# The first memory's key and value products on whole fp32 operands

**Profiler page.** The page is one execution under the profiler, slowest core; times in us unless marked ns, Lnnn a source line. Parts: engine busy times, 40 slices in busy tenths (PEclk is TensorE's granted clock), DMA queues, the critical chain, the costliest instruction groups (busy, mean ns, idle before and its releaser), DMA issues.

```text
span 2658.1 us, 34590 instructions
## 1 busy us (share of the span) xinstructions
PE 2621.4 (99%) x14268; PEld 2258.8 (85%) x14268; DVE 1769.6 (67%) x2122; ACT 1236.4 (47%) x1689; POOL 13.1 (0%) x26
## 2 busy tenths in 40 slices
PE   8999999999999999999999999999999999999998
PEld 7899888888889988888888888888889898899987
DVE  7875797767566776666665544456676658766765
ACT  6445644443445433443433344445354545545654
POOL 0000000000000000000000000000000000000000
PEclk9999999999999999999999999999999999999999
DMA  9996717888687376477766555565656557654343
GB/s 353 359 374 224 272 53 262 309 284 291 217 271 154 119 271 229 158 254 253 248 229 227 198 190 190 189 200 181 190 169 199 176 178 235 217 181 137 102 159 127
DMA packets 335409, 573.53 MB, mean 216 GB/s; under 512 B 22415, under 2 KB 100551, under 8 KB 333976
## 3 DMA queue, kind: packets, MB, share of 16 engines
q1 hardware_dynamic: 332450, 560.45, 62.4%
q0 software_dynamic: 2368, 10.77, 1.2%
q10 hardware_dynamic: 438, 0.15, 0.0%
HBM read 567.11 MB, written 4.21 MB: 215 GB/s over the span
## 4 chain that ended last, share of the span: by engine, by line
PE 93%; DVE 4%; ACT 2%; issue 1%; DMA 1%; SPq 0%; ACTq 0%; DVEq 0%
PE tile_ps L1052 85%; PE misc_ps L1052 6%; DVE w_lo L2236 1%; PE misc_ps L1434 1%; PE misc_ps L1274 1%; ACT w_hi L1686 1%; DMA w_raw<-in_w_mem_kv 1%; PE misc_ps L1538 0%; PE misc_ps L1171 0%; DVE w_guest L2236 0%; ACT mem_t L1927 0%; DVE probs_t L2348 0%; DVE o_hi L2549 0%; DVE o_lo L2550 0%; DVE ada_beside L2328 0%
## 5 line engine op out<-in xcount | busy, mean ns | idle before, releaser
L2236 DVE TENSOR_TENSOR w_lo<-w_raw,w_hi 128x1024 fp32r<-128x1024 f32 x840 | 991.2, 1221 | 713.2 <-ACT w_hi L1686 710.3
L1686 ACT ACTIVATE w_hi<-w_raw 128x1024 fp32r<-128x1024 f32 x840 | 842.8, 1051 | 1083.0 <-PE tile_ps L1052 1039.7
L1052 PE MATMUL tile_ps<-w_hi,h_both 128*128 128x512 f32 x3008 | 818.8, 391 | 2.6 <-DVE w_lo L2236 1.6
L1052 PEld LDWEIGHTS tile_ps<-w_hi,h_both 128*128 128x128 f32 x3008 | 561.2, 188 | 122.5 <-issue 6.4
L1052 PE MATMUL tile_ps<-h_both,w_hi 128*128 128x256 f32 (+1 forms) x2624 | 493.4, 313 | 6.2 <-DVE w_lo L2236 3.5
L1052 PE MATMUL tile_ps<-w_lo,h_both 128*128 128x512 f32 x1504 | 464.2, 389 | 0.0
L1052 PEld LDWEIGHTS tile_ps<-h_both,w_hi 128*128 128x128 f32 x2624 | 360.5, 193 | 9.0 <-DVE w_lo L2236 4.9
L1052 PEld LDWEIGHTS tile_ps<-w_lo,h_both 128*128 128x128 f32 x1504 | 282.3, 188 | 59.0
L1052 PE MATMUL tile_ps<-h_both,w_lo 128*128 128x256 f32 x1632 | 290.2, 282 | 0.0
L1052 PEld LDWEIGHTS tile_ps<-h_both,w_lo 128*128 128x128 f32 x1632 | 260.1, 191 | 28.4
L1052 PE MATMUL tile_ps<-w_hi,o_hi 128*128 128x512 f32 x512 | 161.1, 394 | 1.3 <-DVE w_lo L2236 1.3
(11 more groups left out here) (408 smaller groups left out, 2122.6 us busy)
## 6 DMA issues: line engine op xcount, KB each, us to landing
w_raw<-in_w_in SPq DMA_DIRECT2D x88, 1024.0 KB, 5.0
w_raw<-in_ffn_w_in SPq DMA_DIRECT2D x88, 1024.0 KB, 4.9
w_raw<-in_ada_w SPq DMA_DIRECT2D x80, 1024.0 KB, 5.1
w_raw<-in_w_out SPq DMA_DIRECT2D x48, 1024.0 KB, 5.1
w_raw<-in_ffn_w_down SPq DMA_DIRECT2D x44, 1024.0 KB, 5.2
w_raw<-in_b_w_in SPq DMA_DIRECT2D x33, 1024.0 KB, 5.3
w_raw<-in_a_w_in SPq DMA_DIRECT2D x32, 1024.0 KB, 5.4
w_raw<-in_w_kv SPq DMA_DIRECT2D x24, 1024.0 KB, 5.1
```

The lines of the kernel that those rows point to most:

```text
L1052: return nc.tensor.matmul(o, l, r, start=start, stop=stop, skip_group_check=True)
L1686: f(w_hi[CUT_IN.get(s_, s_ % 2)][:, hf], w_raw[r % 4][:, hf], ACT.Copy).then_inc(cut_hi, 1)
L2236: ins = v.tensor_tensor(w_lo[b][:, hf], w_raw[r % 4][:, hf], f32(w_hi[b][:, hf]), ALU.subtract)
```

**Starting point.**

| what | value |
|---|---|
| median of three runs | 2662.6 us |
| profiled execution | 2659.92 us |
| its span, first to last instruction | 2658.1 us |
| PE busy | 2621.4 us, 99% of the span |
| DVE busy | 1769.6 us, 67% |
| ACT busy | 1236.4 us, 47% |
| granted PE clock, mean | 0.997 |
| DMA mean rate | 216 GB/s over the span |

**Computes.**

```
def memory_attention(q, mem, mem_g, w_mem_kv):
    b, m, _ = mem.shape
    mn = rmsnorm_2(mem, mem_g)
    kv = (mn @ w_mem_kv).reshape(b, m, 2, MEM_HEADS, HEAD_DIM)
    k, v = kv[:, :, 0], kv[:, :, 1]
```

**Change tried.**

`mem_k0` and `mem_v0` become products with `split=False`: no rounding and no low parts for their eight weight pieces, and one gained copy of the memory's rows (`mem_gained`, fp32, written by ACT in `mem_high`) in place of `h_hi` and `h_lo`. PE multiplies the loaded piece by that copy. The product loops of ACT and DVE get a branch for the two names, which does the strips and the other steps that stood between the cuts, and at the end of `mem_v0` cuts the first piece of `mem_k1`. The two early cuts of `mem_k0` in front of the loops are gone, and the semaphore `mem_whole` counts the gained chunks.

```
-PRODUCTS = [Product("mem_k0", 1, 4), Product("mem_v0", 1, 4, mode="N"),
+PRODUCTS = [Product("mem_k0", 1, 4, split=False), Product("mem_v0", 1, 4, mode="N", split=False),
...
+WHOLE = ("mem_k0", "mem_v0")
...
-CUT_EARLY = {"mem_k0": 2, "nsa_zq": 1}
+CUT_EARLY = {"nsa_zq": 1}
...
-    _g.ahead = bool(_g.split and _next and _next.split and (_g.turns == 1 or _next.dmas == 1))
+    _g.next = _next
+    _g.ahead = bool((_g.split or _g.name in WHOLE) and _next and _next.split and (_g.turns == 1 or _next.dmas == 1))
...
+        mem_gained = at("mem_gained", HB, [P, DC, S])
...
-            product("mem_k0", *h, chunk_ready=as_normed("mem0"), between=[lambda: to_features(3)])
+            product("mem_k0", of(mem_gained), chunk_ready=lambda k: [(mem_whole, k + 1)], between=[lambda: to_features(3)])
             for b in range(2):
                 pe.wait_ge(turn_out[b], 2)
-            product("mem_v0", *h)
+            product("mem_v0", of(mem_gained))
...
+                        elif g.name in WHOLE:
+                            for e in range(g.kp):
+                                let_go(e)
+                                do_next(between)
+                            if g.ahead:
+                                cut_first(g.next, 0)
...
             act.wait_ge(vec_ready, 1)
-            cut_first(G["mem_k0"], 0)
-            leave(0)
-            for c in range(4):
-                mem_high("mem0", c)
-            cut_first(G["mem_k0"], 1)
-            for k in range(1, 4):
+            for k in range(4):
                 leave(k)
...
+                        elif g.name in WHOLE:
+                            for e in range(g.kp):
+                                for s, n in AFTER[name][e]:
+                                    strip_piece(s, n)
+                                let_go()
+                                do_next(between)
+                            if g.ahead:
+                                cut_first(g.next, 0)
...
             sums("mem0")
-            cut_first(G["mem_k0"], 0)
-            strip_piece(0, 1)
-            for c in range(4):
-                mem_low("mem0", c)
-            cut_first(G["mem_k0"], 1)
-            for c in range(4, 8):
-                mem_low("mem0", c)
-            strip_piece(0, 2)
-            for c in range(8, DC):
-                mem_low("mem0", c)
```

More of the change, by code:

```diff
@@ L322, in __init__ @@
         self.name, self.n, self.split, self.sums, self.turns, self.tmp = name, n, split, sums, turns, tmp
-NORMS = [Norm("mem0", DC, sums="rows"), Norm("mem1", DC, sums="shared"), Norm("mix", DC, sums="rows", tmp=True),
+NORMS = [Norm("mem0", DC, split=False, sums="rows"), Norm("mem1", DC, sums="shared"), Norm("mix", DC, sums="rows", tmp=True),
          Norm("gla", DC, split=False, sums="heads"), Norm("cq", QR // P, sums="latent"), Norm("ckv", KVR // P, sums="latent"),
@@ L554, in program @@
         for name_, scr, src_, dst_, gain_ in (
-                ("mem0", None, mem_t[:], H_OUT, vec("mem_norm_g_2", 0, DC)),
+                ("mem0", None, mem_t[:], (mem_gained,), vec("mem_norm_g_2", 0, DC)),
                 ("mem1", None, mem_t[:], (mem_hi, mem_lo), vec("mem_norm_g_2", DC, DC)),
@@ L613, in program @@
         st_gate, ld_gate, ld_final = sem("st_gate"), sem("ld_gate"), sem("ld_final")
-        nm_t, nm_hi, nm_lo, nm_plain = sem("nm_t"), sem("nm_hi"), sem("nm_lo"), sem("nm_plain")
+        nm_t, nm_hi, nm_lo = sem("nm_t"), sem("nm_hi"), sem("nm_lo")
+        mem_whole = sem("mem_whole")
         tab_arg, tab_ready = sem("tab_arg"), sem("tab_ready")
@@ L1911, in mem_high @@
                     act.wait_ge(turn_out[c // 4 % 2], c // 8 + 1)
-                f(DEST[name][0][:, c, :], mem_t[:, c, :], ACT.Copy, scale=GAIN[name][:, c:c + 1]).then_inc(nm_hi, 1)
+                f(DEST[name][0][:, c, :], mem_t[:, c, :], ACT.Copy, scale=GAIN[name][:, c:c + 1]).then_inc(
+                    mem_whole if name == "mem0" else nm_hi, 1)
             def x_leaves(g):
                 if g == 0:
+                    act.wait_ge(mem_whole, DC)
                     act.wait_ge(nm_lo, N["mem1"].c0 + DC)
```

**Effect.** About level: a run takes 0.47% more time than it did.

| | median, us | runs | range | profiled execution | its span |
|---|---|---|---|---|---|
| before | 2661.95 | 6 | 2658.67 to 2663.75 | 2659.9 | 2658.1 |
| changed | 2674.16 | 6 | 2672.73 to 2674.92 | 2672.73 | 2670.9 |

The changed kernel takes 1.0047 times as long (95% interval 1.0036 to 1.0058): 12.2 us more by the medians, 12.8 by the two profiled executions.

A forecast was written before the change was run, and what follows sets the result against it. Up to about 155 us PE and a full DMA both bound the kernel, then PE alone. mem_k1 14 us later, added to 2659.9 or the 2662.6 median, gives 2673.9 or 2676.6; predicted 2675, range 2667 to 2681.

The forecast's parts named there:

- The first of the cases: x holds mem_v0 back, mem_k1 begins 13.2 to 15.0 us later and that reaches the end; 14 us taken, chance 0.56.
- The price of a product: Whole fp32 products in mem_k0 and mem_v0: two records each, 6.88 and 6.86 us a piece, 9.6 us more PE work.
- the sixth case: A whole fp32 matmul costs one pass, mem_k1 still waits for its transfer; about 2660 us, chance 0.01.
- The start: First mem_k0 product no longer waits for a low part: begins about 24.2 instead of 24.58 us, gaining 0.4.
- The ring: Buffers free only after PE multiplies: mem_k0 piece 2 issued at 31.3 us instead of 21.55, DMA runs dry.
- The wait behind x: Ahead of mem_v0: its piece 0 lands behind x at about 56.3 us, so PE waits 2.9 us from 53.4.
- the second case: x does not hold mem_v0 back, no wait at 53.4; mem_k1 10.2 us later, 2670 to 2673 us, chance 0.27.
- The third case: Later mem_v0 pieces also come late and the clock falls again; 17 to 20 us, 2677 to 2683, chance 0.06.
- The clock behind it: After PE's wait ahead of mem_v0, a slower granted clock loses 0 to 1.75 us.
- A delay of the transfers in this stage reaches the end in full.: In the first 155 us transfers end last, the DMA is full to 165 us and catches nothing up; 14 us.
- The fourth case: PE's 7.4 us of waits swallow most of its 9.6 us of extra work; 2660 to 2668 us, chance 0.06.
- The fifth case: DVE holds the early stage and loses 26.2 us of work; 4.7 us faster, 2655 to 2658, chance 0.04.

The follow-up runs named there:

- the price alone: Kernel before plus idle fp32 products behind each of the eight mem_k0 and mem_v0 pieces, 9.5 us of TensorE in all; 2664.41 us, 1.0010 of before.
- both moves: Changed kernel with x issued behind the strip after mem_k0 piece 1, and two strips moved behind mem_k1's first piece; 2670.39 us, 1.0035 of before.
- own buffers: Changed kernel with its eight whole pieces in 8 KB buffers outside the ring: four buffers 2664.16 us, six buffers 2664.08 us.
- strips behind: Changed kernel with the two strips ahead of mem_k1's first piece moved behind it in the ring; 2672.27 us, 1.0041 of before.

**Why the prediction was right, and where not.**

- **The result.** Predicted 2675, measured 2674.16. The first of the cases happened: x holds mem_v0 back, mem_k1 is late, and it reaches the end. The forecast shift was 14 us; measured are 12.2 by the medians and 12.8 by the profiled executions. That 2675 came within a microsecond is partly luck: it stood between two bases, the median of three runs and an execution 2.7 us under it.
- **The price of a product.** Predicted 6.88 us a mem_k0 piece and 6.86 a mem_v0 piece, from ten records elsewhere. Measured 6.91 and (88.44 - 5.14 - 55.59) / 4 = 6.93. With it the sixth case, one pass, is out.
- **The start.** 24.27 for 24.2.
- **The ring.** Piece 2 issued at 31.38 for 31.3, mem_v0's piece 0 at 46.98 for 46.8. Share 0.61 over 25:50: the queue ran dry as foreseen.
- **The wait behind x.** There, but 1.74 us and not 2.9: mem_v0's piece landed 0.7 us sooner than worked out (55.6 for 56.3) and TensorE finished mem_k0 0.45 later. From issue to landing x and mem_v0's piece took (KB, us), in the changed kernel:
```profile
x<-in_x SPq DMA_DIRECT2D x1, 2048.0 KB, 11.2
...
w_raw<-in_w_mem_kv SPq DMA_DIRECT2D x1, 1024.0 KB, 8.5
```
 So x landed at 52.7 and the piece behind it at 55.5. That x made the wait was shown by moving x: then the piece took 5.0 us, and mem_v0 began without a wait. So the second case is out. The trace agrees with the rule of the Trainium skill that the prediction cites beside it ("DMA: Bandwidth & Descriptors", section "Queues, rings and completion order"). The third case, more waits within mem_v0, is out too: its 64 records of 55.59 run without one.
- **The clock behind it.** Put at 0 to 1.75 us; it was 0. The stretches behind the two waits of the changed kernel:
```profile
55.60:60.00 4.40, 4.40 (x11) 2.01 (x12) 1.76 (x2) 4.30 (x13) 0.00 (x0) 1.00 1.05 387
...
88.50:92.00 3.50, 3.50 (x17) 3.50 (x18) 2.35 (x1) 0.36 (x1) 0.00 (x0) 0.50 1.05 404
```
 Behind 1.74 us the granted clock is 1.00, behind 5.14 us it is 0.50, the level of 1.2 GHz. These two terms, wait and clock, are most of why mem_k1 came at 88.44 and not at 89.6, and the shift was 12.9 us for 14.
- **From landing to product.** mem_k1's piece landed at 84.89 and TensorE began 3.55 us later, as before:
```profile
84.89 2.00 ACT L1691 ACTIVATE w_hi<-w_raw 128x1024 fp32r<-128x1024 f32 x2 [21.18 <-DMA w_raw<-in_w_mem_kv]
```
- **"A delay of the transfers in this stage reaches the end in full."** Right for the change: 12.9 us at mem_k1, 12.8 at the end. (The stretch that the earlier trace rows leaves out, 100:135, had a share of 0.97 and 353 GB/s, so "full" has small gaps.) In between it is less even than the prediction said: a later wait grew (165.95 in the changed kernel, 2.53 us for 0.65 at 154.83) while the shift there was 11.1, and the clock behind it was 0.95 over 165:200 (1.00 before). That is about 0.05 x 35 = 1.7 us, and it brings the shift back to 12.8. From there to 300 us TensorE does not wait; the forecast had that from about 169 us.
- **"And so does a delay of PE that is larger than the waits which it can fill."** As a rule this is too simple. For TensorE alone 5.5 us at mem_k1 become 2.7 at the end by the medians, 4.7 by the profiled executions (the price alone). With transfers late, 5.3 us at mem_k1 become 9.2 and 10.9 (both moves). So the shift of one start tells the end only where the transfers are as late as TensorE. For the change the prediction had that ("its landing moves by as much as PE does"), and so it was: the landing came at 84.89 for 71.97 and the product at 88.44 for 75.52, both 12.92 us later. The section on the profile before is wrong that PE's idle time lies almost all in the first 155 us: PE is busy 139.81 of them, so 15.2 of its 36.7 idle us lie there. The later waits took nothing off the delay, as the ten records at 1114.15 show.
- **The fourth case,** that the waits swallow TensorE's longer work, was given 0.06 because the issues come later. Both halves are shown: without the late issues it is what happens (the price alone, the own buffers), with them it isn't.
- **The fifth case,** that freeing VectorE is worth something, is out. In the change the hold would have hidden a gain; the price alone and the own buffers, with VectorE busy and freed, end within 0.3 us of each other over before.
- **A small slip in the chances:** by the cases' own chances "within 0.2%" adds up to 0.06 and "faster" to 0.02, for 0.05 and 0.03.

A version that beats the kernel before was not found. The best with whole fp32 products, the one with own buffers, takes 1.0008 to 1.0013 of its time. Where the queue is full from 5 to 200 us, leaving out work of VectorE and ScalarE brought nothing in any run here; fewer bytes ahead of 200 us might, and that wasn't tried.

**What to carry to other kernels.**

When an operand is used straight from its landing buffer, ask who frees that buffer, and when, before counting the copies saved: here the copy was also what let the next transfer go. In a stage whose DMA share is 1, price a change first by the microseconds in which it leaves the queue empty, and then by the work it moves between engines; half or less of TensorE's own extra work reached the end there. And one product's late start doesn't tell the end: look at whether its engine or its transfers are late. And set a rate that is read from one profiled execution against the time of that execution: the median can lie 2 us off.

**What the runs showed of the hardware.**

- A whole fp32 product leaves two records and takes 6.9 us for a piece that three fp32r passes do in 5.5 to 5.8: one product of fp32 is dearer than three of fp32r. By 512 columns it is 6.93 / 8 = 0.87 us against 5.51 / 24 = 0.23, 3.8 times. The Trainium skill ("FP8 and Floating Point Precision", section "TensorE Precision Notes") says that true fp32 takes four passes through the array, high and low part with each other; an estimate from that is 4/3 of the three passes, and the trace, with 1.19 for mem_k0 and 1.26 for mem_v0, comes near it.
- The clock stayed at 1.00 behind a wait of 1.74 us and was at 0.50 over the 3.5 us behind waits of 5.1 (0.54 behind 2.51 before). The length of the wait alone does not tell: it was 1.00 behind the 2.57 us at 117.53 (strips behind) and behind the 3.09 us at 115.38, the row below (both moves):
```profile
115.40:119.00 3.60, 3.60 (x16) 2.99 (x17) 3.01 (x2) 2.28 (x3) 0.00 (x0) 1.00 1.05 373
```
- With own buffers the queue moved 394 and 395 GB/s over 25:50 and 50:75, at a share of 1.05, above the 361 and 374 that the same stretches had at a share of 0.99 and 1.03 before: a full share is not one rate.
